# Two hybrid mixers and two convolution layers: fp32 stages with fences become one pipeline of rounded products

### Which function is being tuned?

```python
def second_block(x, ...):
    for l in range(DEPTH):                                    # 2
        h = rms_norm_2(x, ln_mix_pre[l])
        x = x + rms_norm_2(hybrid_mixer(h, ...), ln_mix_post[l])
        h = rms_norm_2(x, ln_ffn_pre[l])
        x = x + rms_norm_2(conv_ffn(h, ...), ln_ffn_post[l])
```

### What was edited?

The mixers' products become rounded ones and the second block loses its fences behind `moe`. The chunks of both layers are planned beforehand (`hybrid_chunks`), all 256 columns wide; some columns are loaded twice. The norm's root is applied at the eviction (`x_root`, `x_col`). Tiles are done in the order latents, f values with gates, f queries, products of the latents, rotary, f keys, a; the gates are summed by products with `upto`, and the sums stand in spare rows of the f queries and keys, so that one score product brings them in. `relative_bias` is gone: its product stands in the memory part of the first cross attention, the copies through memory in `swiglu` and `moe`. Attention (`attend_rows`) leaves the probabilities unscaled, makes outputs of tokens by features, scales them by the reciprocal at the copy, and transposes four items' outputs at a time into split activations. The norms behind the mixer and the convolution are summed tile by tile (`gather_y`), and the next layer's activations are made tile by tile.

```diff
-        def stream(pe, tiles, x, nk, free, banks, skip=0):
...
-        def norm(x, groups, div, gain, dst, summer=None, eps=EPS_COL, floor=None, work=None, fence=True):
...
-        def norm_in_parts(name, layer, xp, work, c0):
...
-        def relative_bias():
...
+        def together3(pe, specs, x, ready):
+            banks = [next_bank(pe) for _ in specs]
+            for c in sorted({c for c, _ in specs}):
+                weights.need(pe, c)
+            for k in range(DT):
+                pe.wait_ge(*ready(k))
+                for b, (c, a) in zip(banks, specs):
+                    mm = three(pe, b[:, 0:T], [v[:, k, a:a + P] for v in weights.view(c)], ...)
...
+        def enter(gain, first_chunk):
+            @block.scalar
+            def _(act):
+                weights.upper(act, first_chunk)
+                for n in range(DT):
+                    carry_hi(act, n, gain, False)
+                    carry_square(act, n)
+                for c in range(1, SPLITS):
+                    weights.upper(act, first_chunk + c)
...
+        def gather_y(y, wait, lead=None):
+            @block.scalar
+            def _(act):
+                act.preload_act_table_set(LN_EXP)
+                for n in range(DT):
+                    wait(act, n)
+                    if 3 <= n:
+                        act.wait_ge(x_gathered.sem, x_gathered.at(n - 2))
+                    act.activation(x_sq[:, n % 2] if n else x_sum, y[:, n], ACT.Square)...
+            @block.gpsimd
+            def _(pool):
+                for n in range(1, DT - 1):
+                    ...
+                    pool.tensor_tensor(x_sum, x_sum, x_sq[:, n % 2], ALU.add)...
+            @block.tensor
+            def _(pe):
+                pe.matmul(bank[7][:, 0:T], ones[:], x_sum, start=True, stop=False)
+                pe.wait_ge(x_squared.sem, x_squared.at(DT))
+                pe.matmul(bank[7][:, 0:T], ones[:], x_sq[:, (DT - 1) % 2], start=False, stop=True)...
...
+        def add_y(y, root, post, after):
+                for n in range(DT + 2):
+                    if n < DT:
+                        dve.scalar_tensor_tensor(out=y[:, n], in0=y[:, n], scalar=post(n), in1=x_root, ...)
+                    if 1 <= n <= DT:
+                        dve.tensor_tensor(h[:, n - 1], h[:, n - 1], y[:, n - 1], ALU.add)...
+                    if n >= 2:
+                        after(dve, n - 2)
...
+        def add_and_carry(y, post, gain, left):
+            add_y(y, root, post, lambda dve, n: carry_lo(dve, n, gain, False))
...
+        def add_and_norm(y, post, gain, c0, left, xf):
+            add_y(y, root, post, lambda dve, n: None)
+                for n in range(DT):
+                    act.wait_ge(added.sem, added.at(n + 1))
+                    act.activation(sq[:, n], h[:, n], ACT.Square).then_inc(squared.sem, squared.tick())
...
+                    mm = pe.matmul(bank[6][:, 0:T], ones[:], sq[:, n], start=n == 0, stop=n == DT - 1)
...
+                        dve.scalar_tensor_tensor(out=xf[:, n], in0=h[:, n], scalar=gain(n), in1=x_root, ...)
...
+            order = [("cq", 0), ("cq", 1), ("ckv", 0), ("kr", 0), ("fv", 0), ("fv", 1), ("fv", 2), ("fv", 3), ("fq", 0),
+                     ("uq", 0), ("uq", 1), ("fq", 1), ("kn", 0), ("kn", 1), ("mv", 0), ("fq", 2), ("sw", 0), ("sw", 1),
+                     ("sw", 2), ("fk", 0), ("fk", 1), ("dec", 0), ("dec", 1), ("dec", 2), ("fk", 2)]
+            order += [("aq", n) for n in range(3)] + [("ak", n) for n in range(3)] + [("av", n) for n in range(4)]
...
+                    if kind in ("cq", "ckv", "kr", "fq", "fk", "aq", "ak"):
+                        marks[key] = tile3(pe, *column[key], x_parts, ready if key == order[0] else None)
+                    if kind in ("fv", "av"):
+                        marks[key] = rows3(pe, *column[key], x_parts)
...
+        def attend_rows(items, o_rows, ready):
...
+                    m = group(i, 8)
+                    if m is not None:
+                        for t in range(TT):
+                            mm = pe.transpose(o_bank[:, t * P:(t + 1) * P], o_rows[:, t, m * P:(m + 1) * P], ident[:])
...
+                            mm = pe.matmul(bank[6 + j % 2][:, 0:64], pt[:, j % 3, kt], items[j]["val"](kt), ...)
...
+                        dve.tensor_scalar(o_rows[:, items[j]["qt"], s:s + 64], bank[6 + j % 2][:, 0:64],
+                                          small[:, j % 6, 3:4], None, ALU.mult)...
...
-        for l in range(2):
-            hybrid(l)
-            conv_ffn(l)
-        finish()
+        plans = [hybrid_chunks(l) for l in range(2)]
+        enter(lambda n: colv("ln_mix_pre_2", 1, n), plans[0]["c"])
+        for l, p_ in enumerate(plans):
+            ready = hybrid(l, p_, l > 0)
+            ...
+            out_to_y(p_["o"], ready, y)
+            add_and_norm(y, ...)
+            y, left = conv_ffn(l, p_)
+            if l == 0:
+                add_and_carry(y, ...)
+        finish(y)
```

More of the change, by code:

```diff
@@ L604, in setup @@
             release()
[L606 to L633, removed]
@@ new lines, in enter, with _ @@
+        def enter(gain, first_chunk):
+            rebase()
+            @block.scalar
[6 more added lines that the diff above has]
+                    weights.upper(act, first_chunk + c)
+            @block.vector
+            def _(dve):
+                weights.lower(dve, first_chunk)
+                for n in range(DT):
+                    carry_lo(dve, n, gain, False)
+                for c in range(1, SPLITS):
+                    weights.lower(dve, first_chunk + c)
+            gather_squares()
@@ L1459, in _ @@
-                for n in range(6):
-                    dve.wait_ge(flipped.sem, flipped.at(n + 1))
-                    dve.tensor_scalar(bias[:, n], bank[1 + n][:, 0:T], 8.0, None, ALU.mult)
+                for n in range(DT):
+                    dve.wait_ge(tiles_done.sem, marks[n])
+                    dve.tensor_copy(y[:, n], bank[(first + n) % 4][:, 0:T]).then_inc(evicted.sem, evicted.tick())
+                    if n % 2 and n < DT - 1:
+                        weights.lower(dve, c0 + n // 2 + SPLITS)
@@ new lines, in out_to_y, with down_to_y, _ @@
+            gather_y(y, lambda act, n: act.wait_ge(evicted.sem, first + n + 1),
+                     lambda act, n: weights.upper(act, c0 + n // 2 + SPLITS) if n % 2 and n < DT - 1 else None)
+        def down_to_y(made, y):
+            rebase()
+            @block.vector
+            def _(dve):
+                for b in range(4):
+                    dve.wait_ge(tiles_done.sem, made[b])
+                    dve.tensor_copy(y[:, 2 * b:2 * b + 2], bank[4 + b][:, :].rearrange("p (a b) -> p a b", a=2))\
+                       .then_inc(h_new.sem, h_new.tick())
+            gather_y(y, lambda act, n: act.wait_ge(h_new.sem, h_new.at(n // 2 + 1)))
@@ L1493, in _, with out_of @@
+            for n in range(4):
+                column["fv", n], column["av", n] = (plan_["fv"] + n // 2, n % 2), (plan_["av"] + n // 2, n % 2)
+            last_of = {c: key for key, (c, _) in sorted(column.items(), key=lambda kv: place[kv[0]])}
+            used_up = {key: c for c, key in last_of.items()}
+            first, ready, marks = tile_no[0], x_ready(), {}
+            base = evicted.total
+            def out_of(key):
+                return bank[(first + place[key]) % 4]
             @block.gpsimd
@@ L1646, in hybrid @@
-            attend(items)
-            end_phase()
-            y = take(DT, T)
-            co = col_chunks(ins["w_o_2"][l], range(0, D + 1, 256))
-            project(o, DT, tiles_of(co), lambda e, n, ps: e.activation(y[:, n], ps, ACT.Copy))
-            residual_norm(y, "ln_mix_post_2", l)
-            release(mark)
-        def conv_ffn(l):
-            mark = used[0]
-            w = ins["w_up_2"][l]
-            c0 = weights.add(ffn_chunks([(w, 0), (w, D_FF)], ins["w_down_2"][l]))
+                act.preload_act_table_set(LN_EXP)
@@ L1695, in _ @@
                         weights.upper(act, c0 + n // 2 + SPLITS)
-                for c in range(c0 + FT + SPLITS, end):
+                for c in range(c0 + FT + SPLITS, end + 2):
                     weights.upper(act, c)
```

889 lines of the change are left out of this document (514 added, 375 removed).

### Where does the old version spend its time?

One profiled execution on the slowest core, in us unless ns is written; L12 is line 12 of the kernel. 1 busy time (PEld: TensorE's weight loads), 2 busy tenths in 40 slices (PEclk: granted clock), 3 DMA queues, 4 the chain that ended last, 5 costly groups with the idle time before them and its releaser, 6 DMA issues.

```text
span 2940.7 us, 40139 instructions
## 1 busy us (share of the span) xinstructions
PE 2707.0 (92%) x15649; PEld 2339.4 (80%) x15649; DVE 1822.9 (62%) x2360; ACT 1449.5 (49%) x1824; POOL 160.2 (5%) x164
## 2 busy tenths in 40 slices
PE   7998899999798999999999999997798997988997
PEld 6767789999697888887877888785657996756997
DVE  6875365546654879788887878871143762042773
ACT  2132455444652767676766767661234641232652
POOL 0000012210100000000000000000000210000120
PEclk9988999999998999999999999998969998977998
DMA  7221135554142999999999999992303551311550
GB/s 213 86 81 44 41 118 176 187 170 158 49 137 80 350 355 351 331 357 328 360 330 346 343 323 369 319 334 75 109 1 118 183 187 57 110 44 57 187 186 16
DMA packets 338075, 563.53 MB, mean 192 GB/s; under 512 B 16988, under 2 KB 184136, under 8 KB 337896
## 3 DMA queue, kind: packets, MB, share of 16 engines
q1 hardware_dynamic: 326398, 553.64, 54.2%
q10 hardware_dynamic: 11498, 7.34, 0.9%
HBM read 559.88 MB, written 1.06 MB: 191 GB/s over the span
## 4 chain that ended last, share of the span: by engine, by line
PE 85%; DVE 6%; ACT 5%; issue 2%; ACTq 1%; DVEq 1%; DMA 0%; POOLq 0%
PE bank L202 19%; PE bank L204 19%; PE bank L203 19%; PE bank L218 6%; PE bank L1867 3%; PE bank L808 3%; PE bank L828 2%; PE bank L745 1%; PE bank L683 1%; ACT chunks_hi L333 1%; PE bank L2954 1%; PE bank L2948 1%; DVE chunks_lo L341 1%; PE bank L2969 1%; PE bank L816 1%
## 5 line engine op out<-in xcount | busy, mean ns | idle before, releaser
L3078 DVE TENSOR_TENSOR weight_lo<-ring,weight_hi 128x2048 fp32r<-128x2048 f32 x336 | 765.2, 2288 | 158.2 <-ACT weight_hi L3027 156.3
L3027 ACT ACTIVATE weight_hi<-ring 128x2048 fp32r<-128x2048 f32 x336 | 643.5, 1918 | 258.8 <-PE bank L204 255.2
L341 DVE TENSOR_TENSOR chunks_lo<-ring,chunks_hi 128x2048 fp32r<-128x2048 f32 x143 | 329.9, 2308 | 260.2 <-ACT chunks_hi L333 260.2
L202 PE MATMUL bank<-x_parts,chunks_hi 128*128 128x256 f32 x1312 | 377.5, 288 | 9.5 <-DVE x_parts L1164 5.5
L203 PE MATMUL bank<-x_parts,chunks_hi 128*128 128x256 f32 x1312 | 373.1, 284 | 0.0
L204 PE MATMUL bank<-x_parts,chunks_lo 128*128 128x256 f32 x1312 | 373.0, 284 | 0.0
L202 PE MATMUL bank<-weight_hi,xg_parts 128*128 128x512 f32 x896 | 357.3, 399 | 4.9 <-DVE weight_lo L3078 1.9
L204 PE MATMUL bank<-weight_hi,xg_parts 128*128 128x512 f32 x896 | 350.0, 391 | 0.0
L203 PE MATMUL bank<-weight_lo,xg_parts 128*128 128x512 f32 x896 | 349.7, 390 | 0.0
L333 ACT ACTIVATE chunks_hi<-ring 128x2048 fp32r<-128x2048 f32 x143 | 272.4, 1906 | 144.5 <-PE bank L204 144.5
L202 PEld LDWEIGHTS bank<-x_parts,chunks_hi 128*128 128x128 f32 x1312 | 253.3, 193 | 12.4 <-issue 6.8
(11 more groups left out here) (496 smaller groups left out, 4680.0 us busy)
## 6 DMA issues: line engine op xcount, KB each, us to landing
ring<-in_moe_w_gate SPq DMA_DIRECT2D x112, 1024.0 KB, 6.4
ring<-in_moe_w_up SPq DMA_DIRECT2D x112, 1024.0 KB, 6.3
ring<-in_moe_w_down SPq DMA_DIRECT2D x112, 1024.0 KB, 7.2
ring<-in_w_up SPq DMA_DIRECT2D x44, 1024.0 KB, 5.1
ring<-in_w_down SPq DMA_DIRECT2D x22, 1024.0 KB, 4.9
ring<-in_w_in SPq DMA_DIRECT2D x18, 1024.0 KB, 5.3
ring<-in_xa_w_kv SPq DMA_DIRECT2D x16, 1024.0 KB, 5.5
ring<-in_da_w_qkv SPq DMA_DIRECT2D x12, 1024.0 KB, 5.1
```

The costliest lines, as they stand in the source:

```text
L202: pe.matmul(dst, l[0], r[0], start=first, stop=False, skip_group_check=True)
L341: dve.tensor_tensor(self.lo[:, n % SPLITS], ring[:, c.slot], self.hi[:, n % SPLITS].bitcast(F32), ALU.subtract).then_inc(self.rest.sem, se ...
L3027: act.activation(weight_hi[:, slot(m, odd + next_)], ring[:, m % RING], ACT.Copy)\
L3078: dve.tensor_tensor(weight_lo[:, at_], ring[:, m % RING], weight_hi[:, at_].bitcast(F32), ALU.subtract)\
```

### What were the times without the change?

| | |
|---|---|
| median of 3 runs | 2948.15 us (2945.85 to 2949.34) |
| profiled execution, its own time | 2942.47 us, span 2940.7 us |
| mean granted TensorE clock | 0.942 |
| PE busy | 2707.0 us, 92% of the span, 15649 matmuls |
| PEld, DVE, ACT, POOL busy | 80%, 62%, 49%, 5% |
| from memory | 563.53 MB, mean 192 GB/s |

### Faster or slower?

The kernel now needs 6.3% less time.

The changed kernel takes 2759.1 us (median of four runs, 2757.3 to 2769.3); its ratio to the kernel before is 0.9365, with a 95% interval of 0.934 to 0.9389. Forecast were 2768 us and a range of 2736 to 2810. The profiled execution took 2760.4 us, with a span of 2758.6. Run again beside the last experiments (after_again), the same kernel gave 2758.9 us and 0.9363 (0.9345 to 0.9381), and a second profile.

A forecast was written before the change was run, and what follows sets the result against it. TensorE was taken as the bound, 85% of what ended last. Gains 50.5 + 24.5 + 47.8 + 27.8 + 24.2 + 7.3 - 2 = 180.1 off 2942.5 gave 2762.4, with 5.7 added 2768 us; range 2736 to 2810.

The forecast's parts named there:

- Entry and first projections: From the experts' end through layer 0's projections: 144.6 us falls to 94.1, a gain of 50.5, with 5.3 of stalls.
- Second layer's projections: Layer 1's projections: 24 tiles at 2.88 us, 12.4 of small products and 5.3 of stalls give 86.8, a gain of 24.5.
- no first tile drags: Layer 1's projections: four tiles made at a time, 1.44 us of matmuls per activation tile, about match DVE's pace.
- Attentions: Both layers' attentions: eight groups at 4.9 us plus additions make 50.5 us each, gains of 24.2 and 23.6.
- The hole: Ahead of attention: the last weight rest in DVE's queue delays the start by 3.8 us net of the first score.
- PE cools in it, 4 us: Start of each attention: PE cools during the wait for DVE's last weight rest, adding 4 us.
- Rival A: Attentions run at 1.2 GHz: 1.5 us more a group, 12 an attention, 2792 us in all; chance 20%.
- w_o and norms: From the product with w_o through the norms to the first convolution product: 39.5 us, between 36 and 46.
- The turn: From the first convolution's last product to layer 1's first product: 33.7 us falls to 9.5, a gain of 24.2.
- The copies of three quarters of the result hide in the last chunk: At the first convolution's end: these copies hide in the last chunk, leaving a copy of 0.7 us after the last product.
- Rival B: Projections: DVE's and ACT's written order sets the pace, 14 us a layer more, 2796 us in all; chance 14%.
- Rival C: Mixers' products run at 1.2 GHz, adding 209 us for two layers, 2977 us in all; chance 3%.

The follow-up runs named there:

- e4: The changed kernel with the second layer's first four tiles made one by one, not together: 2762.5 us.
- e2: The changed kernel with nine useless plain products on PE behind the third score, while DVE rests the last weight: 2741.5 us.
- e6: The changed kernel with the last weight split moved behind each attention and the first six heads' scores zero-padded to 128 rows: 2729.2 us, ratio 0.9262.
- e7: The changed kernel with DVE copying four banks before the rest of the next layer's second weight chunk, at the first convolution's end: 2757.1 us.
- e9: e6 and e7 together, with DVE also waiting for POOL's last add of squares before that weight rest: 2730.1 us, ratio 0.927.
- e10: The changed kernel with only the first of three products done in each mixer tile ahead of attention: projections 68.40 and 72.08 us.
- e3: The changed kernel with the first six heads' scores zero-padded to 128 rows, the idle ahead of attention kept: 2736.8 us.
- e11: The changed kernel with nine useless 128-row products on PE ahead of the seventh item's score: 2756.4 us in one run.

### Why was the prediction right, and where it was not?

- **Entry and first projections**: 94.1 forecast, 93.7 measured. The first product came 5.6 us after the experts' last add (5.0). PE idles 2.0 us in the stretch (88.10 less 86.13), not the 5.3 taken from `diff_mixer`; against that the first tile took 6.5 us (5.2 forecast), with PE busy throughout at a clock of 0.50:

```profile
1992.86:1999.36 6.50, 6.50 (x25) 5.77 (x26) 6.50 (x8) 6.27 (x11) 4.86 (x7) 0.50 0.71 204
```

  Two errors that cancel, which is luck.
- **Second layer's projections**: 86.8 forecast, 88.0 measured; that no first tile drags, e4 bore out.
- **Attentions**: 50.5 forecast, 54.5 and 49.7 measured (50.1 and 49.6 in the second profile). The number is nearly right and its working is not. The hole is 3.76 us, as priced (3.8). What failed is "PE cools in it, 4 us", a term for which the prediction names no row: the clock stays at 0.50 through all 64-row heads and into those behind. e2, where nothing falls, takes 42.2 us; the forecast without its cooling term was 46.5. Of the 4.3 between them 2.6 are the first group, which takes 6.1 us together with the hole where 3.8 + 4.9 stood. The other 1.7 are in the seven groups behind it: 4.9 was right for those with 64-row scores (4.97 in e2), and too much for the others (4.59 and 4.55), which come near the lower bound of 4.55. On top of 42.2 half clock cost 12.2 and 7.4 us, not 4. Again two errors of opposite sign, and luck that they nearly meet.
- **Rival A** (attentions at 1.2 GHz, 20%) is what happened, in part of each attention. Its price was too low: 1.5 us a group was put for half clock, measured are 3.3 with 64 rows (8.22 less 4.97) and 2.1 with 96 (6.72 less 4.59). With these, all eight groups at half clock would have cost some 20 us an attention, an estimate, not 12. Its reading that the clock was 1.00 in the first heads before does not hold: the first window of the earlier trace rows lies in the latent heads and the start of the decay heads, and the first heads, with 128 rows, began at 0.50 and rose within them:

```profile
2130.03:2136.51 6.48, 5.98 (x19) 4.18 (x20) 3.35 (x19) 4.25 (x14) 0.00 (x0) 0.50 0.00 0
2136.51:2146.07 9.56, 9.04 (x48) 5.67 (x47) 6.64 (x34) 4.79 (x21) 0.00 (x0) 1.00 0.01 3
```

  Its argument "the first heads' scores now have 64 rows" named the place. The transposes were not the reason: by the rule of the Trainium skill, "TensorE: Matmul & The Clock Gate", section "Part 4: PE-mode transpose", the full clock would not engage; the trace differs, as in e6 the same transposes stand in two attentions of 37.67 us at 1.00.
- **w_o and norms**: 39.5 forecast, 36.3 and 37.1 measured (38.0 and 37.9 in the second profile). That is the low end of the stated 36 to 46; which terms of the chain were too large no run shows.
- **The turn**: 9.5 forecast, 10.7 measured. "The copies of three quarters of the result hide in the last chunk" is the step that failed: DVE did a weight rest ahead of them, and POOL's last add ended 5.1 us behind the last product, not 4.1. e7 and e9 showed the second half of it, POOL behind the same rest. The turn's terms add up to 9.5 only if the copy's 0.7 is counted ahead of the 4.1; otherwise to 8.8.
- **The end**: 17.5 forecast, 16.2 measured; the copies do hide there, as no next weight stands ahead of them.
- **Convolutions**: no change forecast, 192.7 and 192.7 measured against 192.9 and 192.4.
- **First block**: 2 us lost were forecast; its end came 1.9 us later than before (1987.3 against 1985.4), but it varies by 10 us between profiles of the same code, so this is not shown.
- **Rival B** (the written order of DVE and ACT paces the projections, 14%): refuted by e10, where the same order passes in 68.4 and 72.1 us. **Rival C** (half clock in the mixers' products): the clock was 0.96 and 0.98, refuted.
- The 5.7 us put on top of the profiled execution, because the median before lay above it, were not there: 2760.4 and 2759.1. With them the forecast stood 9 us above the median; the sum itself was 2762.4 for a profiled execution that took 2760.4.

### What carries over to other kernels?

Read the clock of each stage beside its busy share: a full PE at 0.50 looks like a bound and is a loss, here 7 to 12 us an attention. Keep the engine ahead of PE free where PE enters a loop of products on few rows (put a weight split behind the loop, not in front of it), and pad few-row products to 128 rows with zeros where that is cheap: both together gave 30 us beyond the change. Before moving a long DVE operation into a gap, look whether POOL adds in it.

### What did the runs show of the hardware that was not expected?

- The granted clock of one and the same loop was 0.50 or 1.00 by what ran ahead of it. With scores of 64 rows it did not return by itself in 15 of 15 attentions; it rose within the heads with 96 rows in 11 of them, and in the decay heads in 4 (in the first layer's first profile at 2119.8 us); with 128 rows it was back 4 to 5 us behind the hole (e3).
- The padding costs nothing on PE: a 64-row score over 256 keys took 0.70 us at full clock (e2, e11), one of 128 rows 0.65 (e6), and a group 4.97 and 4.37.
- A POOL add of 128x256 took 2.59 us beside a DVE subtraction of 2.37 us; the median is 0.74.
